# A hybrid diffusion trunk on one core: modulation pieces at other places, and three kinds of elementwise work of the delta rule's inverse on GpSimd

**Profiler page.** How to read it: one execution, slowest core, us unless ns; L and a number is a source line. 1 busy time by engine, 2 the same in 40 slices (tenths; PEclk the granted TensorE clock), 3 DMA queues, 4 the chain that set the end, 5 groups by cost and what they waited for, 6 DMA issues and landing times.

```text
span 2438.2 us, 40429 instructions
## 1 busy us (share of the span) xinstructions
PE 2192.5 (90%) x17837; PEld 1306.2 (54%) x17837; DVE 831.9 (34%) x1676; ACT 425.7 (17%) x808; POOL 0.2 (0%) x4
## 2 busy tenths in 40 slices
PE   3999688885899999898967788999999999999896
PEld 2445577773546888765846443433333345655633
DVE  1320675767553222317235534111110111222212
ACT  2220221214432221313214310000000000000000
POOL 0000000000000000000000000000000000000000
PEclk8999799997899999999988787999999999999998
DMA  9252131322001333130330136989999999988875
GB/s 342 106 207 89 45 131 37 111 101 69 1 1 36 103 104 104 61 121 20 104 141 34 52 121 269 408 344 370 405 355 407 354 398 410 403 323 292 330 306 201
DMA packets 160515, 476.39 MB, mean 195 GB/s; under 512 B 8292, under 2 KB 34389, under 8 KB 147925
## 3 DMA queue, kind: packets, MB, share of 16 engines
q1 hardware_dynamic: 160341, 473.80, 51.7%
HBM read 472.73 MB, written 1.05 MB: 194 GB/s over the span
## 4 chain that ended last, share of the span: by engine, by line
PE 61%; DVE 7%; issue 1%; ACT 1%; DMA 1%; DVEq 0%; ACTq 0%
PE ps L1284 22%; PE ps L1294 11%; PE ps L1076 10%; PE ps L781 4%; PE ps L1093 3%; PE ps L718 3%; PE ps L1258 2%; PE ps L1250 2%; PE ps L1098 1%; PE ps L1046 1%; PE ps L1181 1%; PE ps L995 1%; PE ps L1021 1%; PE ps L770 1%; DVE mem L2475 0%
## 5 line engine op out<-in xcount | busy, mean ns | idle before, releaser
L1284 PE MATMUL ps<-mem 128*32 128x256 f32 (+3 forms) x4352 | 411.2, 412 | 11.4 <-DVE mem L2469 6.2
L1284 PEld LDWEIGHTS ps<-mem 128*32 128x32 f32 (+1 forms) x4352 | 183.2, 118 | 214.3 <-issue 150.4
L1294 PE MATMUL ps<-mem 128*32 128x256 f32 (+1 forms) x2240 | 271.1, 465 | 0.8 <-issue 0.8
L1462 ACT ACTIVATE mem<-ps 128x512 f32<-128x512 f32 (+7 forms) x276 | 148.6, 539 | 686.3 <-PE ps L718 291.5
L718 PE MATMUL ps<-const,mem 128*128 128x128 f32 (+3 forms) x853 | 150.8, 319 | 115.8 <-DVEq L2197 24.6
L1076 PE MATMUL ps<-r,r 128*128 128x512 f32 x1056 | 239.7, 389 | 1.5 <-DVEq L339 1.5
L718 PEld LDWEIGHTS ps<-const,mem 128*128 128x128 f32 (+3 forms) x853 | 114.5, 163 | 206.2 <-issue 140.9
L1076 PEld LDWEIGHTS ps<-r,r 128*128 128x128 f32 x1056 | 198.1, 188 | 43.5 <-DVEq L339 2.3
L2469 DVE TENSOR_TENSOR mem<-mem,ps 128x256 f32<-128x256 f32 (+2 forms) x56 | 27.2, 518 | 478.1 <-PE ps L1284 478.0
L1294 PEld LDWEIGHTS ps<-mem 128*32 128x32 f32 (+1 forms) x2240 | 107.9, 121 | 152.4 <-issue 124.2
L1284 PE MATMUL ps<-mem,const 128*64 128x512 f32 (+1 forms) x768 | 146.8, 540 | 0.0
(11 more groups left out here) (288 smaller groups left out, 2105.0 us busy)
## 6 DMA issues: line engine op xcount, KB each, us to landing
mem<-in_o_exp_gate SPq DMA_DIRECT2D x112, 1024.0 KB, 11.5
mem<-in_o_exp_up SPq DMA_DIRECT2D x112, 1024.0 KB, 13.9
mem<-in_o_exp_down SPq DMA_DIRECT2D x112, 1024.0 KB, 13.3
mem<-in_e_mod_w SPq DMA_DIRECT2D x12, 2048.0 KB, 13.0
mem<-in_o_mod_w SPq DMA_DIRECT2D x12, 2048.0 KB, 9.2
mem<-in_e_ffn_gate SPq DMA_DIRECT2D x11, 1024.0 KB, 5.4
mem<-in_e_ffn_up SPq DMA_DIRECT2D x11, 1024.0 KB, 7.9
mem<-in_e_w_in SPq DMA_DIRECT2D x5, 2048.0 KB, 17.8
```

The source lines that it names most:

```text
L1284: ins = pe.matmul(ps[g.size * s:g.size * s + g.size, bank, 0:cols], xs[:, k, g.slots], w[:, kk, cols * s:cols * s + cols], start=(k == 0), ...
L1294: ins = pe.matmul(ps[g.size * o:g.size * o + g.size, bank, 0:g.ys], turned[:, g.b, j, g.size * s:g.size * s + g.size], w[:, f, g.ys * o:g. ...
L1462: return act.activation(dst, src, ACT.Copy)
```

**Timings so far.**

| | before |
|---|---|
| device time, median of 3 | 2440.3 us |
| device time of the profiled execution | 2440.06 us |
| its span | 2438.2 us |
| TensorE busy | 2192.5 us (90%) |
| VectorE busy | 831.9 us (34%) |
| ScalarE busy | 425.7 us (17%) |
| GpSimd busy | 0.2 us |
| DMA | 476.39 MB, mean 195 GB/s |
| mean granted TensorE clock | 0.944 |

**Computes.**

```python
m_l = jnp.split((silu_c @ mod_w + mod_b)[:, None, :], 6, axis=-1)      # c (1,1024), mod_w (1024, 6144)
m_c = jnp.split((silu_cc @ mod_w + mod_b)[None, None, :], 6, axis=-1)  # two conditions share mod_w
...
L = jnp.where(strict, jnp.einsum('nbhid,nbhjd->nbhij', kb, kc) * decay, 0.0)
eye = jnp.eye(C, dtype=jnp.float32)                                     # C = 64, 8 heads, 2 directions
t_inv = lax.linalg.triangular_solve(eye + L, jnp.broadcast_to(eye, L.shape), left_side=True, lower=True)
u = t_inv @ vb                                                          # vb = v * beta
...
k_tail = kc * jnp.exp(g_last[..., None] - gc)[..., None]
...
S = S * jnp.exp(gl)[..., None, None] + jnp.swapaxes(k_t, -1, -2) @ v_new
```

**Change tried.** The even layer's pieces 4 to 7 move from between the projection's groups to stage gprep. The three places between the levels of each of the four tiles take the next twelve pieces: even 8 to 11, then odd 0 to 7. Odd 8 to 11 come after seg1, in stage gdn. The order of the loads follows. GpSimd gets a program: the masking of each level's blocks (`level_blocks`), the scaled keys and the scaled values (`tails`), which VectorE did; new semaphores `l_ready` and `tails` join them to the rest. VectorE adds the biases of even 4 to 11 after seg0.

```diff
--- before.py
+++ after.py
@@ -269,18 +269,18 @@
         w_in = a["e_w_in"][0]
         MOD_FIRST = 4
-        MOD_AFTER = {2 * n: MOD_FIRST + n for n in range(12 - MOD_FIRST)}
+        MOD_EARLY = 8
         e_mod = [mod_load("e_mod_w", n, "emod_prod") for n in range(MOD_FIRST)]
         e_qkv = []
         for n in range(3):
             e_qkv.append(simple(w_in, 512 * n, 512 * n + 512, "qkvT_made", 4 * n + 4))
-            e_mod += [mod_load("e_mod_w", MOD_AFTER[b], "emod_prod") for b in range(4 * n, 4 * n + 4) if b in MOD_AFTER]
         R_CH = [(0, 512), (512, 1024), (1024, 1312)]
         e_row = []
         for n, (c0, c1) in enumerate(R_CH):
             e_row.append(simple(w_in, EVEN_T + c0, EVEN_T + c1, "erow_made", 4 * n + 4))
-            e_mod += [mod_load("e_mod_w", MOD_AFTER[b], "emod_prod") for b in range(12 + 4 * n, 16 + 4 * n) if b in MOD_AFTER]
-
+
+        e_mod += [mod_load("e_mod_w", n, "emod_prod") for n in range(MOD_FIRST, MOD_EARLY)]
+        e_mod += [mod_load("e_mod_w", n, "emod_prod", slots=(2, 3)) for n in range(MOD_EARLY, 12)]
         o_mod = [mod_load("o_mod_w", n, "omod_prod", slots=(2, 3)) for n in range(12)]
         e_out = [simple(a["e_w_out"][0], 512 * n, 512 * n + 512, "eout_made", 4 * n + 4, slots=(2, 3)) for n in range(2)]
         e_gu = []
@@ -315,6 +315,10 @@
         o_ukv = simple(a["o_w_ukv"][0], 0, 1024, "ukv_made", 8, ("orow_made", made), slots=(0, 1))
         o_out = [simple(a["o_w_out"][0], 512 * n, 512 * n + 512, "oout_made", 2 * n + 2) for n in range(2)]
         N_STREAM = len(stream)
+        MODS = [("emod", n) for n in range(12)] + [("omod", n) for n in range(12)]
+        IN_TILE = 3
+        mods_of = lambda t: MODS[MOD_EARLY + IN_TILE * t:MOD_EARLY + IN_TILE * t + IN_TILE]
+        mods_done = lambda t: MOD_EARLY + IN_TILE * t
         landed_at, per_slot = [], [0] * RING
         for i, (parts, *_r) in enumerate(stream):
@@ -808,17 +812,6 @@
                     ins = turn(4 + b % 2, t, sil_c[:, b % 2, t * P:t * P + P])
                 ins.then_inc(S("conv_tr"), 1)
-            def emod_beside(b):
-
-                if b - 2 in MOD_AFTER:
-                    u = MOD_AFTER[b - 2]
-                    mod_turn("emod", u, 6 + u % 2)
-                if b in MOD_AFTER:
-                    u = MOD_AFTER[b]
-                    if u >= MOD_FIRST + 2:
-                        pe.wait_ge(*nth("emod_cols", u - 1))
-                    mod_products("emod", e_mod[u], 6 + u % 2)
-
             sil_c = tmp[:, :, 0:512]
             for b in range(12):
                 arrived(pe, e_qkv[b // 4])
@@ -829,7 +822,6 @@
                     ins = pe.matmul(ps[:, b % 4, :], w[:, k, (b % 4) * P:(b % 4 + 1) * P], aT[:, k, :],
                                     start=(k == 0), stop=(k == KB - 1))
                 ins.then_inc(S("qkvT_made"), 1)
-                emod_beside(b)
                 if b >= 2:
                     conv_turn(b - 2)
             conv_turn(10)
@@ -840,9 +832,15 @@
                 w = sv(e_row[n], 8, c1 - c0)
                 jobs += [(e_row[n], [aT[:, k, t * P:t * P + P] for k in range(KB)], [w[:, k, :] for k in range(KB)], c1 - c0)
                          for t in ALL]
-            rows("erow_made", "erow_ev", jobs, beside=lambda g: emod_beside(12 + g))
+            rows("erow_made", "erow_ev", jobs)
             phase_over(pe, "eproj")
+            for u in range(MOD_FIRST, MOD_EARLY):
+                mod_products("emod", e_mod[u], u)
+                if u > MOD_FIRST:
+                    mod_turn("emod", u - 1, u - 1)
+            mod_turn("emod", MOD_EARLY - 1, MOD_EARLY - 1)
+            pe.wait_ge(*nth("emod_cols", MOD_EARLY))
             phase_over(pe, "gprep")
             lhs_cum = (C("le"), C("ge"))
@@ -850,18 +848,19 @@
             chunk_of = C("chunk_of").rearrange("p (c j) -> p c j", c=2)
             eye_c = C("eye_c")
-            def omod_piece(t, n):
-
-
-                u, piece = 3 * t + n // 7, n % 7
-                if n >= 21:
+            def mod_piece(t, n):
+
+
+                at, piece = n // 7, n % 7
+                if at >= IN_TILE:
                     return
+                tag, u = mods_of(t)[at]
                 if piece == 0:
                     if n:
-                        pe.wait_ge(*nth("omod_cols", u))
-                    mod_products("omod", o_mod[u], 6)
+                        pe.wait_ge(*nth("emod_cols", mods_done(t) + at))
+                    mod_products(tag, (e_mod if tag == "emod" else o_mod)[u], 6)
                 if piece == 5:
-                    mod_turn("omod", u, 6)
+                    mod_turn(tag, u, 6)
             for seg in range(2):
                 for tl in range(2):
@@ -883,7 +882,7 @@
                         pe.wait_ge(*nth("inv_x", 12 * t))
                     for b in range(8):
                         if b == 6 and t:
-                            pe.wait_ge(*nth("omod_cols", 3 * t))
+                            pe.wait_ge(*nth("emod_cols", mods_done(t)))
                         if b == 4:
                             pe.wait_ge(*nth("row_ready", 2 * t + 1))
                         if b == 6:
@@ -917,9 +916,11 @@
                     beside = 0
                     for lv in range(6):
                         for d in range(2):
-                            omod_piece(t, beside)
+                            mod_piece(t, beside)
                             beside += 1
                             pe.wait_ge(*nth("inv_c", 12 * t + 2 * lv + d + 1))
+                            if lv == 0 and d == 0:
+                                pe.wait_ge(*nth("l_ready", 2 * t + 2))
                             if lv > 0:
                                 pe.wait_ge(*nth("inv_x", 12 * t + 2 * (lv - 1) + d + 1))
                             for h in range(HEADS):
@@ -949,6 +950,7 @@
                             ins.then_inc(S("inv_z0"), 1)
                 pe.wait_ge(*nth("inv_x", 12 * (2 * seg + 2)))
+                pe.wait_ge(*nth("tails", 12 * (seg + 1)))
                 for n in range(4):
                     N = 4 * seg + n
                     where = []
@@ -981,6 +983,11 @@
                     each(3, lambda d, tl, cs, ds_, h, hs: AT[cs, tl, d, hs], lambda d, cs, ds_, hs: vn[cs, hs], True)\
                         .then_inc(S("sc_o2"), 1)
                 phase_over(pe, f"seg{seg}")
+            for n, (tag, u) in enumerate(MODS[mods_done(TILES):]):
+                mod_products(tag, o_mod[u], 4 + n)
+                if n:
+                    mod_turn(tag, u - 1, 3 + n)
+            mod_turn("omod", 11, 7)
             pe.wait_ge(*nth("omod_cols", 12))
             phase_over(pe, "gdn")
@@ -1546,7 +1553,7 @@
             def mod_row(tag, u, bank):
                 act.wait_ge(*nth(tag + "_prod", u + 1))
-                if u >= 2:
+                if u >= 2 or tag == "omod":
                     act.wait_ge(*nth(tag + "_turned", u - 1))
                 copy(mrow[:, u % 2, :], ps[:, bank, :]).then_inc(S(tag + "_row"), 1)
@@ -1568,15 +1575,6 @@
             act.wait_ge(*nth("x_in", 32))
             norm_T("en0", ALL, 0, lambda t: aT[:, :, t * P:t * P + P])
-            def emod_beside(b):
-
-                if b - 3 in MOD_AFTER:
-                    u = MOD_AFTER[b - 3]
-                    mod_cols("emod", u, 6 + u % 2)
-                if b - 1 in MOD_AFTER:
-                    u = MOD_AFTER[b - 1]
-                    mod_row("emod", u, 6 + u % 2)
-
             sil_c = tmp[:, :, 0:512]
             for b in range(12 + 2):
                 if b < 12:
@@ -1587,13 +1585,11 @@
                     if b >= 3:
                         act.wait_ge(*nth("conv_tr", b - 2))
                     act.activation(sil_c[:, (b - 1) % 2, :], tmp[:, (b - 1) % 2, 512:1024], ACT.Silu).then_inc(S("conv_silu"), 1)
-                if b < 12:
-                    emod_beside(b)
                 if b >= 2:
                     act.wait_ge(*nth("conv_tr", b - 1))
                     copy(qkvrow[:, :, (b - 2) * P:(b - 2) * P + P], ps[:, 4 + b % 2, :].rearrange("p (t n) -> p t n", t=4))\
                         .then_inc(S("conv_ev"), 1)
-            rows("erow_made", "erow_ev", erow_dst, before=lambda g: emod_beside(12 + g))
+            rows("erow_made", "erow_ev", erow_dst)
             phase_over(act, "eproj")
             for t in ALL:
@@ -1605,6 +1601,11 @@
             act.wait_ge(*nth("g_e", 1))
             act.activation(gl_[:], ge_[:], ACT.Ln, bias=1.0).then_inc(S("g_ln"), 1)
             act.activation(gbeta[:], rowbuf[:, :, 528:544], ACT.Exp, scale=-1.0).then_inc(S("b_e"), 1)
+            for u in range(MOD_FIRST, MOD_EARLY):
+                mod_row("emod", u, u)
+                if u > MOD_FIRST:
+                    mod_cols("emod", u - 1, u - 1)
+            mod_cols("emod", MOD_EARLY - 1, MOD_EARLY - 1)
             phase_over(act, "gprep")
             MOD_ROW, MOD_COLS = [(1, 1), (3, 0), (5, 0)], [(2, 0), (3, 1), (5, 1)]
             for seg in range(2):
@@ -1628,9 +1629,9 @@
```

(74 more changed lines are left out.)

**Estimate beforehand.** The prediction took TensorE to bound the projection and a tile's inverse, and VectorE the gate preparation. Projection, gate preparation, tiles and late loads summed as 2440 - 22 + 3 - 12 + 6 = 2415 us, range 2402 to 2430.

**After the run.** Run time stayed within half a per cent, up by 0.44%.

The changed kernel took 2450.47 us (median of 20 runs, 2442.86 to 2460.47), the kernel before 2439.58 us (20 runs, 2434.89 to 2445.69): a ratio of 1.0044 with a 95% interval of 1.0033 to 1.0054, so it became slower by 0.4%, about 11 us. Its runs also spread wider.

The account below looks back on a forecast made before the run.

Parts of the forecast that it names:

- The projection ends 22 us earlier: In the projection, TensorE sets the time; eight pieces at about 2.8 us each leave, so it ends 22 us earlier.
- The gate preparation grows by 3 us: In the gate preparation, four pieces join; the chain of row, turn and columns ends a little after VectorE, adding 3 us.
- The tiles gain 12 us: In the four delta rule tiles, VectorE loses maskings and scalings; each tile gains about 3 us, 12 us for four.
- A tile gains 3 us from the maskings: In a tile's inverse, VectorE loses twelve maskings, some 8.5 us; TensorE's 38.86 us stay the floor, gaining about 3 us.
- GpSimd has room up to 2.4 us for each operation: In a tile's inverse, 18 GpSimd operations in 44.40 us leave room for about 2.4 us each, most beside the products.
- the rival forecast: GpSimd operations of 2.6 us or more set each level; tiles grow 5 to 8 us, about 2450 us; slower given 0.05.
- The late loads add 6 us to stage gdn: Behind the second segment, the last two pieces' slots come free only there; loads take 9.2 us to land, adding 6 us.

Follow-up runs that it names:

- the moves alone: The modulation pieces moved as in the change, VectorE keeping maskings, scaled keys and scaled values, against the kernel before: 2445.38 us, ratio 1.0020.
- GpSimd alone: GpSimd does the maskings, scaled keys and scaled values, pieces left where they were, against the kernel before: 2439.39 us, ratio 0.9997.

**Why the prediction was wrong.**

The forecast was 2415 us, from 2440 - 22 + 3 - 12 + 6; measured were 2450.47 us. The 22 us are the projection, the 3 the gate preparation, the 12 the four tiles of the delta rule and the 6 the stage gdn behind them.

- **The projection ends 22 us earlier: right.** TensorE bounded it, each of eight pieces cost 1.92 us of products and 0.95 us of turns there, and it ended 21.9 us earlier.
- **The gate preparation grows by 3 us: the mechanism right, the size wrong.** It grew by 6.7 us (15.90 to 22.59). TensorE and ScalarE work there in a chain that ends behind VectorE, as forecast, but TensorE went at half its clock for most of it; the timeline after shows its wait for ScalarE and the doubled prices:

```profile
237.37 1.87 PE L768 MATMUL ps<-const,mrow 128*128 128x2 f32 x8 [6.24 <-ACT mrow L1469]
239.16 3.64 PE L761 MATMUL ps<-mem,scol 128*32 128x512 f32 x16
```

  I had read a granted clock of 0.60 there and still took prices from a stretch at 1.00. With 64 small matmuls put into the 6.24 us of waiting, products took 1.92 us again and the stage 19.2 us, 3.3 us over the 15.90: most of the miss is the half clock.
- **The tiles gain 12 us: wrong, and this is the step that turned the sign.** The two segments lost 20.0 us. The sum had no term for what made them longer. The main cause is that TensorE stood still inside groups of matmuls, waiting for its next instructions while 2 MB weight loads were under way: 10.2 us of such gaps against 0.7 us before.

  About as much again was lost at the half clock: in the two tiles of the second segment TensorE was busy 9.5 us longer with all but the same matmuls, most of it behind a gap. 1.7 us of it stand before any gap: from the first to the second piece's products the first of these tiles took 16.35 us where it had taken 15.21 us, partly at half clock, and it took 16.3 to 16.7 us in every run with the pieces moved.

  That the gaps are late instructions was shown in three ways. With the pieces moved and VectorE keeping its work, the gaps were there all the same (6.9 us in the second segment, where the change has 8.4, and 2445.4 us for the kernel). With the loads cut to an eighth, the tile whose loads were small had no gap and took 57.8 us where it had taken 64.8 us, while the next tile, with two full loads, kept both of its gaps. With 128 instructions put in front, the second segment fell from 154.35 to 139.21 us and the kernel to 2442.3 us; with 256, as many as one instruction packet of 16 KB holds at 64 bytes each, all its four gaps were back at the same matmuls (154.01 us, the kernel 2446.6 us). So neither the maskings nor the pieces themselves cost this time: the change moved the ends of the packets to where the loads are.
- **A tile gains 3 us from the maskings: wrong apart from the gaps.** With the maskings and scalings on GpSimd and the pieces left in place the kernel took 2439.4 us, no difference. From the first to the second piece's products in a tile, where the early levels lie, the second tile of the second segment took 14.80 us after and 15.22 us before, both without a gap and at full clock: 0.4 us gained. The whole of that tile took 55.20 us with the 128 instructions more, with 0.6 us of gaps in it, and 55.60 us before, so a tile gained 0.4 to 1.0 us. TensorE's wait for a masking passed from VectorE to GpSimd (9.6 to 7.3 us over eight), and in the later levels VectorE had waited for TensorE already (before, its subtractions there waited 29.9 us for TensorE in the two segments).
- **GpSimd has room up to 2.4 us for each operation: right.** It took 1.28 and 1.04 us, so the rival forecast, that a price of 2.6 us or more sets each level, did not come about; the 2450 us that it gave were met by luck. The groups in the segments after (count, busy us, mean ns):

```profile
L1876 POOL TENSOR_TENSOR mem<-mem,const 128x512 f32<-128x512 f32 x48 | 61.2, 1284 | 430.6 <-DVE mem L2139 369.5 <-PE ps L930 54.7 <-DVE mem L2154 6.3
L1886 POOL TENSOR_TENSOR mem<-mem,gbeta 64x512 f32<-64x512 f32 x16 | 16.6, 1039 | 1.3
```

  The Trainium skill's "GPSIMD Engine Reference", section 4.1, puts two-input operations at about twice VectorE's time; the trace has 1.28 us against 0.69 us and agrees.
- **The late loads add 6 us to stage gdn: the wait right, the size in part by luck.** It grew by 6.1 us (14.38 to 20.52). TensorE waited 4.49 us for the load of a piece whose slot came free only there, and its products then took 3.64 us at half clock, which the forecast had at 1.92 us. In three other runs with the pieces moved, where the last turns and products went at half clock too, the stage took 23.8 to 24.4 us.

```profile
571.26 3.64 PE L761 MATMUL ps<-mem,scol 128*32 128x512 f32 x16 [4.49 <-DMA mem<-in_o_mod_w]
```

The gate preparation and the stage gdn alone ate 12.8 of the 21.9 us. Without any loss in the segments the change would thus have gained about 9 us by this sum, not 25. No run shows that: with the pieces moved, VectorE keeping its work and 128 instructions more, the kernel measured 2437.6 us beside 2440.0 us, which is not a difference. It still had 4.5 us of gaps in the first segment, and its stage gdn took 24.2 us.

**What to carry to other kernels.**

Work that moves to where an engine is idle does not keep its price: here TensorE came back from idleness at half its clock (products 3.64 in place of 1.92 us), so take prices from rows at the clock of the new place. And moving instructions in a program of tens of thousands moves the ends of its instruction packets; where "issue" waits stand inside a group that has no wait, put half a packet of cheap instructions ahead and look again, before blaming or praising the change itself. A wait for an engine's result is not shortened by a slower engine with more time, except by as much as it starts earlier: here eight waits shrank from 9.6 to 7.3 us in all.

**What the runs showed of the hardware.**

- TensorE can run out of instructions. The instruction queue q8 moved 141 packets and 2.31 MB, 16 KB each; TensorE has 2 x 17837 = 35674 instructions of matmul and weight load, 253 to a packet, and in one tile of 1135 matmul and 1134 weight-load instructions the queue moved 9 packets. The gaps of the changed kernel, 0.9 to 2.7 us long, come only beside full weight loads or at their end, and come back when the stream is later by 256 instructions. The Trainium skill's "Runtime: NRT & Kernel Launch", section "Instruction fetch mechanics", has blocks of 16 KiB or 256 instructions, and calls the cost of crossing one "mostly hidden"; the trace agrees on the size, and up to 2.7 us at a time were not hidden here. By what the loads delay a packet, no run here shows.
- VectorE's operations with two operands in SBUF become slower beside GpSimd. The masking of the attention blocks, 0.69 us with the moves alone, took 1.30 us after (and 1.29 us with GpSimd alone), while a subtraction that reads PSUM (L2163) kept 0.69 us. After:

```profile
L2163 DVE TENSOR_TENSOR mem<-mem,ps 128x512 f32<-128x512 f32 x40 | 27.5, 688 | 105.8 <-PE ps L942 105.7
...
L2146 DVE TENSOR_TENSOR mem<-mem,const 128x512 f32<-128x512 f32 x8 | 10.4, 1301 | 0.3
```

  With the moves alone:

```profile
L2106 DVE TENSOR_TENSOR mem<-mem,const 128x512 f32<-128x512 f32 x8 | 5.5, 692 | 0.3
```

  The Trainium skill's "Advanced Engine Details and Errata", section "GPSIMD Details", states that GpSimd shares a read and a write interface with VectorE and conflicts with its instructions of two SBUF inputs; the trace agrees.
